# One unrolled run of 32 retention units, with the latent transposes moved into its last steps

## The chip, the cores and the metric

The kernel runs on one core of one Trainium2 chip, as one launch. The metric is the device time of the whole program in microseconds (us). A core has five engines with a program each: PE (TensorE: matrix products and transposes, with its weight loads PEld), ACT (ScalarE), DVE (VectorE), POOL (GpSimd) and SP (SyncE, which issues DMAs). They run side by side and meet only at semaphores: an instruction waits until a semaphore has reached a count, and adds to one when it is done. Each engine works through its own program in order.

## The reference

One transformer block over 1024 tokens of width 1024, all in 32-bit floats. Two groups of heads read the same normalised input, and their results are joined:

```python
h = rmsnorm(x, mix_norm_g[i])
z = h @ w_in[i]
rq, rk, rv, rg, c_q, c_kv, k_pe = jnp.split(z, IN_SPLITS, axis=-1)
ret = retention(rq.reshape(shp), rk.reshape(shp), rv.reshape(shp), rg, positions)
att = mla(c_q, c_kv, k_pe, positions, q_norm_g[i], w_uq[i], kv_norm_g[i], w_ukv[i])
x = x + jnp.concatenate([ret, att], axis=-1) @ w_o[i]
```

`retention` has 4 heads of width 128. In each, tokens are taken in order; a state (128x128) carries what earlier tokens left, decayed by a factor of the head. Its output is normalised over each head's 128 columns and multiplied by `silu(gate)`. `mla` is attention from two latents, `c_q` (256 columns) and `c_kv` (128 columns), and a shared rotated key `k_pe` (64 columns): the latents are normalised and multiplied by up-projections into 4 heads of queries, keys and values. A gated feed-forward part, a gated extra embedding and a last norm follow; the change does not touch them.

## The kernel before, in words

Every 32-bit product is made of three: each operand is split into a rounded high part (a copy on ACT, names ending in `_hi`) and a low part (a subtraction on DVE, `_lo`), and PE adds high x high, high x low and low x high (lines 204 to 206 in `product`, 669 in `three`). Tokens are taken as 8 tiles of 128.

Stage 1 (`pe_1` and its fellows) makes the normalised, transposed input HTH/HTL and the latents CKV, one 128x512 row block for each tile, which is ready before stage 2 begins.

Stage 2 (`pe_2`, `act_2`, `pool_2`, `dve_2`) is retention. A unit is one head and one tile: 32 units, in the order of heads. For a unit, PE makes the projection (24 products of 512 columns, L204 to L206), ACT copies it out with scale and silu (`z_out`, L521 and L522), DVE and POOL rotate queries and keys (L595; L548 and L549, `rot`), PE transposes both (L490, L491), ACT copies them (`qk_out`, L528), PE makes the scores (L496), DVE multiplies the decay in (`r_probs`, L608) and scales the query (`qd_out`, L601), PE makes output and new state (L506, L508, L509, `r_okv`), DVE takes statistics (L613), updates the state (L617, `r_state`) and aggregates (L621), POOL computes the reciprocal root (L559, L561, `gn_rstd`), DVE normalises (L624, `gn_rows`) and POOL multiplies the gate in (L564, `r_done`). These links are spread over steps: step s has unit s's projection, unit s-1's transposes, unit s-2's scores and unit s-3's output, so that the small products of older units stand behind a projection on PE. The 32 units are two passes of a hardware loop (`Fori`) over 16 units each; a pass has 16 steps with a projection and three without. Constants of a pass's two heads are copied into HCON by three small DVE copies at its head. Within the steps, ACT and DVE also split the weights of the next head (L179, L182) into one of two slots of the buffer WF; the slot that the last head has read is later CT.

Stage 3a (`pe_3a`, `act_3a`, `dve_3a`, `pool_3a`) makes what all attention heads share. PE transposes the 8 latent blocks (L768, 4 transposes each) into four PSUM banks in turn, ACT makes CT's high part (L697), DVE the low part (L723); up-projection weights are split (ACT L691 and L693, DVE L711 and L716; of head 0 ACT L805 and L806, DVE L810 and L812). Then, tile after tile, PE makes the rotated queries of all heads and the values (L669), DVE multiplies by the cosine and sine tables (L744), POOL adds (L756, L757), DVE splits (L732, L734), PE transposes the rotated queries (L789, `turn`), and ACT copies them to QRA (L705, `b_qr`).

Stage 3b goes head by head: `head_queries` and `head_keys` on PE (L669 again, 12 and 6 products of 512 columns), their high parts on ACT (`head_hi`, L840; L835 and L842 copy the rotated query), low parts on DVE (`head_lo`, L851, `a_lo`), then for each query tile scores (L880), mask and maximum on DVE (L954, L956), exponential on ACT (L921, which needs a table load first), transposes and values (L887, L896). Heads 0 to 2 are three passes of a loop; at the end of each the next head's queries and keys are made.

Nothing but the order of each engine's program, and the waits written in it, sets the order of work.

## Time and profile before

| what | value |
|---|---|
| time, median of 3 runs | 1305.94 us (1305.46 to 1308.83) |
| the profiled execution's own time | 1310.64 us |
| its span, first to last instruction | 1308.5 us |
| PE busy | 1254.4 us, 96% of the span |
| DVE, ACT, POOL busy | 55%, 37%, 37% |
| mean granted TensorE clock | 0.992 of full |

The span is the time between the first and the last instruction on the core in one profiled execution; about 2 us lie around it. A busy share is the time in which an engine has an instruction in work; it is a mean over all stages. The granted clock tells how fast TensorE was let run: 1.00 is its upper level (2.4 GHz), 0.50 its lower (1.2 GHz).

### The profile page before, as it was taken

Reading aid. Unit: us, or ns where it says so; the run is one execution under the profiler, and the core shown is the slowest. Engines: PE = TensorE matmul, PEld = TensorE weight load, DVE = VectorE, ACT = ScalarE, POOL = GpSimd, SP = SyncE. Lnnn points to the kernel's source line nnn. Section 1 sums busy time; section 2 is a strip of 40 time slices with the busy share of each in tenths; the row PEclk is TensorE's granted clock in tenths of the full one; section 3 lists DMA queues with packets and bytes.
Section 4 is the critical chain, followed back from the end, with each engine's and each line's share of the span. In section 5 each row is a group of like instructions: output and inputs, shape, how many; then the busy total and the mean of one; then the engine's idle time right before and its main releaser. Section 6 shows DMA issues by size and latency. Waiting matters only on the chain.

```text
span 1308.5 us, 17340 instructions
## 1 busy us (share of the span) xinstructions
PE 1254.4 (96%) x6052; PEld 1053.1 (80%) x6052; DVE 715.9 (55%) x1203; ACT 488.5 (37%) x896; POOL 482.2 (37%) x502
## 2 busy tenths in 40 slices
PE   6999989988999999999999999999999999899997
PEld 6888878877888788878888888888888778678886
DVE  3644444467665416844444554444488798764434
ACT  5732232235665304533333333333334334413422
POOL 2323433432000002463335554433587787600001
PEclk9999999989999999999999999999999999899999
DMA  6411110010011400053233323322554464330002
GB/s 205 135 33 50 33 48 32 0 41 1 1 63 67 145 1 1 1 153 114 80 89 121 121 82 121 117 80 85 177 169 153 161 209 145 113 113 1 1 33 96
DMA packets 101685, 110.80 MB, mean 85 GB/s; under 512 B 4849, under 2 KB 68721, under 8 KB 101617
## 3 DMA queue, kind: packets, MB, share of 16 engines
q1 hardware_dynamic: 101328, 109.38, 25.8%
q8 instruction: 41, 0.67, 0.2%
q10 hardware_dynamic: 288, 0.52, 0.1%
q14 instruction: 28, 0.22, 0.1%
HBM read 86.29 MB, written 23.59 MB: 84 GB/s over the span
## 4 chain that ended last, share of the span: by engine, by line
PE 69%; issue 13%; POOL 8%; DVE 4%; DMA 2%; ACT 2%; POOLq 0%; SPq 0%; ACTq 0%; DVEq 0%
PE PS L1532 10%; PE PS L1533 10%; PE PS L1531 10%; PE PS L204 3%; PE PS L205 3%; PE PS L206 3%; PE PS L880 3%; PE PS L896 3%; PE PS L2217 2%; PE PS L2216 2%; PE PS L2215 2%; PE PS L1863 2%; PE PS L1864 2%; PE PS L1865 2%; PE PS L2226 2%
## 5 line engine op out<-in xcount | busy, mean ns | idle before, releaser
L204 PE MATMUL PS<-WF,HTH 128*128 128x512 f32 (+1 forms) x448 | 177.3, 396 | 2.5 <-ACT X L338 1.8
L206 PE MATMUL PS<-WF,HTL 128*128 128x512 f32 (+1 forms) x448 | 173.7, 388 | 0.0
L205 PE MATMUL PS<-WF,HTH 128*128 128x512 f32 (+1 forms) x448 | 173.5, 387 | 0.0
L1252 DVE TENSOR_TENSOR X<-X,PS 128x512 f32<-128x512 f32 x172 | 110.7, 679 | 77.9 <-PE PS L206 52.6
L1531 PE MATMUL PS<-HTH,WF 128*128 128x512 f32 x336 | 130.8, 389 | 0.0
L1533 PE MATMUL PS<-HTH,WF 128*128 128x512 f32 x336 | 130.8, 389 | 0.0
L1532 PE MATMUL PS<-HTL,WF 128*128 128x512 f32 x336 | 130.8, 389 | 0.0
L1464 DVE TENSOR_TENSOR WF<-RAW,WF 128x512 fp32r<-128x512 f32 x63 | 69.5, 1105 | 81.9 <-ACT WF L1454 81.9
L1531 PE MATMUL PS<-WF 128*128 128x512 f32 x252 | 98.7, 392 | 2.7 <-issue 2.7
L204 PEld LDWEIGHTS PS<-WF,HTH 128*128 128x128 f32 x448 | 84.6, 189 | 17.8 <-issue 2.2
L1532 PE MATMUL PS<-WF 128*128 128x512 f32 x252 | 98.8, 392 | 0.0
L1533 PE MATMUL PS<-WF 128*128 128x512 f32 x252 | 98.8, 392 | 0.0
L206 PEld LDWEIGHTS PS<-WF,HTL 128*128 128x128 f32 x448 | 84.4, 188 | 16.3
L205 PEld LDWEIGHTS PS<-WF,HTH 128*128 128x128 f32 x448 | 84.6, 189 | 14.8
L1863 PE MATMUL PS<-HTH 128*128 128x512 f32 x200 | 78.2, 391 | 0.0
L1864 PE MATMUL PS<-HTL,HTH 128*128 128x512 f32 x200 | 77.9, 389 | 0.0
L1865 PE MATMUL PS<-HTH,HTL 128*128 128x512 f32 x200 | 77.9, 389 | 0.0
L217 POOL TENSOR_SCALAR ST<-ST 128x1 f32<-128x1 f32 x24 | 5.3, 223 | 190.4 <-ACT HTH L1244 112.6
L1672 POOL TENSOR_TENSOR TMP<-TMP 128x512 f32<-128x512 f32 x10 | 16.1, 1606 | 157.2 <-DVE TMP L1656 157.2
L1532 PEld LDWEIGHTS PS<-HTL,WF 128*128 128x128 f32 x336 | 63.1, 188 | 13.1
L1531 PEld LDWEIGHTS PS<-HTH,WF 128*128 128x128 f32 x336 | 63.1, 188 | 13.1
L1533 PEld LDWEIGHTS PS<-HTH,WF 128*128 128x128 f32 x336 | 63.1, 188 | 13.0
(254 smaller groups left out, 2814.2 us busy)
## 6 DMA issues: line engine op xcount, KB each, us to landing
hid<-TMP SPq DMA_DIRECT2D x74, 256.0 KB, 2.3
TMP<-hid SPq DMA_DIRECT2D x25, 512.0 KB, 4.1
RAW<-in_w_ffn_gate SPq DMA_DIRECT2D x22, 512.0 KB, 4.2
RAW<-in_w_ffn_up SPq DMA_DIRECT2D x22, 512.0 KB, 5.4
RAW<-in_w_ffn_down SPq DMA_DIRECT2D x22, 512.0 KB, 5.4
X<-in_x SPq DMA_DIRECT2D x16, 512.0 KB, 4.5
RAW<-in_w_in SPq DMA_DIRECT2D x32, 256.0 KB, 3.2
TAB<-hid SPq DMA_DIRECT2D x9, 512.0 KB, 4.9
```

Of the source, the lines that this page charges most:

```text
L204: nc.tensor.matmul(dst, HTH[:, k, tok], w_h, start=(k == 0), stop=False)
L205: nc.tensor.matmul(dst, HTH[:, k, tok], w_l, start=False, stop=False)
L206: last = nc.tensor.matmul(dst, HTL[:, k, tok], w_h, start=False, stop=(k == K - 1))
L880: last = nc.tensor.matmul(dst, a[:, tok], b[:, blk], start=(i == 0), stop=(i == 4))
L1252: nc.vector.tensor_tensor(x, x, src, ALU.add).then_inc(done, 1)
L1464: nc.vector.tensor_tensor(part(name, 1), part_raw(j, name), part(name, 0).bitcast(F32), ALU.subtract).then_inc(f_w_lo, 1)
L1531: nc.tensor.matmul(dst, w_h, m_h, start=(first and k == 0), stop=False, skip_group_check=True)
L1532: nc.tensor.matmul(dst, w_h, m_l, start=False, stop=False, skip_group_check=True)
L1533: last = nc.tensor.matmul(dst, w_l, m_h, start=False, stop=(k == 3), skip_group_check=True)
L1863: nc.tensor.matmul(dst, h_h, w_h, start=(q < 3 and k == 0), stop=False, skip_group_check=True)
L1864: nc.tensor.matmul(dst, h_h, w_l, start=False, stop=False, skip_group_check=True)
L1865: last = nc.tensor.matmul(dst, h_l, w_h, start=False, stop=(k == 1), skip_group_check=True)
```

## The change

**One run.** The loop of two passes over 16 units becomes straight code over 32 units (`NR`). Only three steps without a projection remain, at the end. HCON and its copies go; constants are read where they lie. The last weights that stage 2 splits (the first half of the output weights) are split by one copy and one subtraction of 1024 columns, in place of two each of 512 with a gain of one.

**Latents.** The eight latent transposes, their ACT copies and DVE subtractions move. PE makes latents 0 to 2 behind the last projection and ahead of the last unit's transposes, 3 and 4 ahead of the scores and the output of the last two steps, and 5 to 7 behind them. `LAT_BANK` names the PSUM bank of each. ACT copies 0 and 1 inside stage 2, the rest between the weight copies of stage 3a. DVE subtracts 0 and 1 ahead of the last unit's query scaling, 2 to 4 behind the aggregations of the last three units, and 5 to 7 among the weight subtractions.

**First head.** Head 0's query products go ahead of the last `turn` of stage 3a, and ACT's copies of them ahead of the last copy to QRA, into other banks than before for `turn`. For all heads the first copy of the rotated query moves behind the first key copy, and the scores of tiles 0 to 3 wait for the low part of the first half of the keys alone.

```diff
@@ -430,7 +430,6 @@
-        UNITS = 16
+        NR = HEADS * T
...
+        LAT_BANK = (7, 4, 5, 0, 1, 2, 3, 0)
+
+        def latents_turn(e, t):
+            if t == 0:
+                e.wait_ge(lat_rope, 5)
+                e.wait_ge(lat_rows, 2 * T)
+            elif t < 3:
+                e.wait_ge(z_out, 2 * (NR - 2 + t))
+            elif t == 3:
+                e.wait_ge(qk_out, NR)
+            elif t == 4:
+                e.wait_ge(r_probs, NR)
+            elif t == 5:
+                e.wait_ge(gn_rows, NR - 1)
+            elif t == 6:
+                e.wait_ge(r_state, NR)
+            else:
+                e.wait_ge(lat_lo, 4)
+            for k in range(4):
+                last = nc.tensor.transpose(PS[:, LAT_BANK[t], k * P:k * P + P], CKV[:, t, k * P:k * P + P], ident)
+            last.then_inc(lat_turned, 1)
+
+        def latents_hi(e, t):
+            if t == 0:
+                e.wait_ge(z_proj, NR)
+            e.wait_ge(lat_turned, t + 1)
+            nc.scalar.copy(CT[0][:, :, t * P:t * P + P],
+                           bank(LAT_BANK[t]).rearrange("p (k n) -> p k n", k=4)).then_inc(lat_hi, 1)
+
+        def latents_lo(e, t):
+            e.wait_ge(lat_hi, t + 1)
+            d = slice(t * P, t * P + P)
+            nc.vector.tensor_tensor(CT[1][:, :, d], bank(LAT_BANK[t]).rearrange("p (k n) -> p k n", k=4),
+                                    CT[0][:, :, d].bitcast(F32), ALU.subtract).then_inc(lat_lo, 1)
...
         def pe_2(e):
             e.wait_ge(ckv_out, 3 * T)
-            with e.Fori(0, HEADS * T // UNITS) as i:
-                B = i * UNITS
-                for s in range(UNITS + 3):
-                    if s < UNITS:
-                        if s % T == 0:
-
-                            e.wait_ge(w_lo, M_RET + 4 * (s // T + 1) + i * 8)
-                        e.wait_ge(z_out, B * 2 + 2 * max(0, s - 1))
-                        product(bank(4 + s % 2), s % T, 1 - s // T).then_inc(z_proj, 1)
...
+            for s in range(NR + 3):
+                if s < NR:
+                    if s % T == 0:
+                        e.wait_ge(w_lo, M_RET + 4 * (s // T + 1))
+                    if s >= 2:
+                        e.wait_ge(z_out, 2 * (s - 1))
+                    product(bank(4 + s % 2), s % T, 1 - s // T % 2).then_inc(z_proj, 1)
+                if s == NR:
+                    for t in range(3):
+                        latents_turn(e, t)
+                u = s - 1
+                if 0 <= u < NR:
+                    e.wait_ge(rot, 3 * u + 2)
+                    if u:
+                        e.wait_ge(qk_out, u)
+                    nc.tensor.transpose(PS[:, B_T, 0:P], Z(u)[:, 0:P], ident)
+                    nc.tensor.transpose(PS[:, B_T, P:2 * P], Z(u)[:, P:2 * P], ident).then_inc(qk_turned, 1)
+                if s > NR:
+                    latents_turn(e, s - NR + 2)
...
+            for s in range(NR + 1):
+                if s < NR:
+                    e.wait_ge(z_proj, s + 1)
...
+                    nc.scalar.activation(Z(s)[:, 3 * P:4 * P], b[:, 3 * P:4 * P], ACT.Silu, scale=r).then_inc(z_out, 1)
+                else:
+                    latents_hi(e, 0)
+                    latents_hi(e, 1)
...
+                    if head < HEADS - 1:
+                        mixed_hi(GK, head % 2, c, raw(c))
+                    else:
+                        granule_hi(e, head % 2, c, M_WO0 + c)
...
         def dve_2(e):
-            with e.Fori(0, HEADS * T // UNITS) as i:
-                B = i * UNITS
-                e.wait_ge(rot, B * 3)
-                e.wait_ge(r_state, B)
-                nc.vector.tensor_copy(HCON[:, 0:2], CST[:, bass.ds(i * 2 + C_KDEC, 2)]).then_inc(s_hcon, 1)
...
+            for s in range(NR + 3):
+                if s < NR:
...
+                if s == NR:
+                    latents_lo(e, 0)
+                    latents_lo(e, 1)
...
+                    nc.vector.bn_aggr(ST[:, 64:66], ST[:, 68:74]).then_inc(gn_stats, 1)
+                    if s >= NR:
+                        latents_lo(e, s - NR + 2)
+                    e.wait_ge(gn_rstd, u + 1)
...
         def act_3a(e):
+            latents_hi(e, 2)
             e.wait_ge(s_att, 64)
-            e.wait_ge(z_proj, NR)
             for k in range(2):
                 nc.scalar.copy(WR[0][:, k].rearrange("p (h n) -> p h n", h=HEADS),
                                all_heads(QK, HD, ROPE)[:, k]).then_inc(b_w, 1)
+            latents_hi(e, 3)
+            latents_hi(e, 4)
             nc.scalar.copy(WV[0].rearrange("p (h n) -> p h n", h=HEADS), all_heads(2 * HD, HD, HD)).then_inc(b_w, 1)
+            for t in range(5, T):
+                latents_hi(e, t)
             head_w_hi(e, 0)
-            for t in range(T):
-                e.wait_ge(lat_turned, t + 1)
-                nc.scalar.copy(CT[0][:, :, t * P:t * P + P],
-                               bank(t % 4).rearrange("p (k n) -> p k n", k=4)).then_inc(lat_hi, 1)
             for t in range(T + 2):
                 if t < T:
                     e.wait_ge(b_v, t + 1)
                     nc.scalar.copy(VALL[:, t], bank(4 + t % 2)).then_inc(b_v_out, 1)
+                if t == T + 1:
+                    head_hi(e, 0, 0)
                 if t >= 2:
                     e.wait_ge(b_turn, t - 1)
                     nc.scalar.copy(QRA[:, :, (t - 2) * P:(t - 1) * P],
-                                   bank((t - 2) % 4).rearrange("p (h n) -> p h n", h=HEADS)).then_inc(b_qr, 1)
+                                   bank(t % 4).rearrange("p (h n) -> p h n", h=HEADS)).then_inc(b_qr, 1)
 
         def dve_3a(e):
             for k in range(2):
@@ -712,16 +753,14 @@
                                         all_heads(QK, HD, ROPE)[:, k],
                                         WR[0][:, k].rearrange("p (h n) -> p h n", h=HEADS).bitcast(F32),
                                         ALU.subtract).then_inc(b_w_lo, 1)
+            latents_lo(e, 5)
             e.wait_ge(b_w, 3)
             nc.vector.tensor_tensor(WV[1].rearrange("p (h n) -> p h n", h=HEADS), all_heads(2 * HD, HD, HD),
                                     WV[0].rearrange("p (h n) -> p h n", h=HEADS).bitcast(F32),
                                     ALU.subtract).then_inc(b_w_lo, 1)
+            latents_lo(e, 6)
+            latents_lo(e, 7)
             head_w_lo(e, 0)
-            for t in range(T):
-                e.wait_ge(lat_hi, t + 1)
-                d = slice(t * P, t * P + P)
-                nc.vector.tensor_tensor(CT[1][:, :, d], bank(t % 4).rearrange("p (k n) -> p k n", k=4),
-                                        CT[0][:, :, d].bitcast(F32), ALU.subtract).then_inc(lat_lo, 1)
 
...
         def pe_3a(e):
+            for t in range(5, T):
+                latents_turn(e, t)
+            e.wait_ge(b_w_lo, 3)
             e.wait_ge(gn_rows, NR)
-            e.wait_ge(r_state, NR)
-            e.wait_ge(lat_rope, 5)
-            e.wait_ge(lat_rows, 2 * T)
-            for t in range(T):
-                if t >= 4:
-                    e.wait_ge(lat_lo, t - 3)
-                for k in range(4):
-                    last = nc.tensor.transpose(PS[:, t % 4, k * P:k * P + P], CKV[:, t, k * P:k * P + P], ident)
-                last.then_inc(lat_turned, 1)
-            e.wait_ge(b_w_lo, 3)
-            e.wait_ge(z_out, 2 * NR)
 
             def queries(t):
-                e.wait_ge(lat_lo, t + 1)
+                e.wait_ge(lat_lo, max(t + 1, 3))
                 if t >= 2:
...
                 for h in range(HEADS):
-                    last = nc.tensor.transpose(PS[:, t % 4, h * P:h * P + P], QS[t % 2][:, h * P:h * P + P], ident)
+                    last = nc.tensor.transpose(PS[:, (t + 2) % 4, h * P:h * P + P], QS[t % 2][:, h * P:h * P + P], ident)
...
             turn(T - 2)
+            e.wait_ge(b_qr, 6)
+            head_queries(e, 0, 0)
+            head_queries(e, 0, 1)
             turn(T - 1)
...
-            if part == 1:
-
-                nc.scalar.copy(QR[:, 0:2 * P], rotary(h, slice(0, 2 * P))).then_inc(a_qr, 1)
             for n in (2 * part, 2 * part + 1):
                 where, b = PLACES[n]
                 e.wait_ge(a_proj, h * 4 + n + 1)
                 blk = slice((b % 2) * HALF, (b % 2 + 1) * HALF)
                 nc.scalar.copy(where[0][:, blk], bank(b)).then_inc(a_hi, 1)
+                if n == 2:
+                    nc.scalar.copy(QR[:, 0:2 * P], rotary(h, slice(0, 2 * P))).then_inc(a_qr, 1)
             if part == 1:
                 nc.scalar.copy(QR[:, 2 * P:S], rotary(h, slice(2 * P, S))).then_inc(a_qr, 1)
...
         def pe_head(e, h, early, after):
             def scores(t):
-                if t == 0:
-                    e.wait_ge(a_lo, h * 4 + 4)
+                if t in (0, 4):
+                    e.wait_ge(a_lo, h * 4 + (4 if t else 3))
...
         def pe_3b(e):
             e.wait_ge(b_qr, T)
-            head_queries(e, 0, 0)
-            head_queries(e, 0, 1)
             head_keys(e, 0)
             with e.Fori(0, HEADS - 1) as h:
...
         def act_3b(e):
-            head_hi(e, 0, 0)
             head_hi(e, 0, 1)
```

How the change moves instructions on PE, first at the border between the two passes, that is between unit 15's last links and unit 16's projection. The names are lines of the kernel, the buffers they read and write, and the semaphores they wait for. Before:

```order
L494 REGISTER_ALU
L496 MATMUL PS<-TMP 128x128 [waits r_probs,qk_out]
L502 REGISTER_ALU [waits qd_out,r_probs]
L506 MATMUL PS<-TMP 128x128 [waits gn_rows,r_state,rot]
L508 MATMUL PS<-TMP 128x128
L509 MATMUL PS<-TMP,GB 128x128
L502 REGISTER_ALU [waits qd_out,r_probs]
L506 MATMUL PS<-TMP 128x128 [waits gn_rows,r_state,rot]
L508 MATMUL PS<-TMP 128x128
L509 MATMUL PS<-TMP,GB 128x128
L477 REGISTER_ALU
L477 COMPARE_AND_BRANCH
```

After:

```order
L526 MATMUL PS<-CST,TMP 128x128 [waits qk_out,rot]
L527 MATMUL PS<-CST,TMP 128x128
L535 MATMUL PS<-TMP 128x128 [waits r_probs,qk_out]
L547 MATMUL PS<-TMP 128x128 [waits r_state,rot,gn_rows,qd_out,r_probs]
L549 MATMUL PS<-TMP 128x128
L550 MATMUL PS<-TMP,GB 128x128
L204 MATMUL PS<-WF,HTH 128x512 [waits z_out,w_lo]
L205 MATMUL PS<-WF,HTH 128x512
L206 MATMUL PS<-WF,HTL 128x512
```

Before, the last scores and three outputs of a pass stand in a row with nothing between them, and a branch closes the pass; after, a unit's small products are followed by the next unit's projection.

The same engine at the end of retention. L768 before and L493 after are the latent transposes, four to a latent. Before:

```order
L506 MATMUL PS<-TMP 128x128 [waits gn_rows,r_state,rot]
L508 MATMUL PS<-TMP 128x128
L509 MATMUL PS<-TMP,GB 128x128
L477 REGISTER_ALU
L477 COMPARE_AND_BRANCH
L768 MATMUL PS<-CST,X 128x128 [waits lat_rope,lat_rows,r_state,gn_rows]
L768 MATMUL PS<-CST,X 128x128 x15
L768 MATMUL PS<-CST,X 128x128 [waits lat_lo]
L768 MATMUL PS<-CST,X 128x128 x3
```

After, from latent 1 to latent 3:

```order
L493 MATMUL PS<-CST,X 128x128 [waits z_out]
L493 MATMUL PS<-CST,X 128x128 x3
L493 MATMUL PS<-CST,X 128x128 [waits z_out]
L493 MATMUL PS<-CST,X 128x128 x3
L526 MATMUL PS<-CST,TMP 128x128 [waits qk_out,rot]
L527 MATMUL PS<-CST,TMP 128x128
L535 MATMUL PS<-TMP 128x128 [waits r_probs,qk_out]
L547 MATMUL PS<-TMP 128x128 [waits r_state,rot,gn_rows,qd_out,r_probs]
L549 MATMUL PS<-TMP 128x128
L550 MATMUL PS<-TMP,GB 128x128
L493 MATMUL PS<-CST,X 128x128 [waits qk_out]
L493 MATMUL PS<-CST,X 128x128 x3
```

All eight latents stood behind the last output and its normalised rows; now the first four stand ahead of or among the small products of the last units.

DVE at the same place. L624 before and L661 after are the normalisation, L601 and L633 the query scaling, L608 and L641 the decay. Before:

```order
L624 TENSOR_SCALAR TMP<-PS,ST 128x128 [waits r_done,gn_rstd]
L601 TENSOR_TENSOR TMP<-TMP,GB 128x128 [waits r_okv,qk_out]
L608 TENSOR_TENSOR TMP<-PS,CST 128x128 [waits r_okv,r_scores]
L613 BN_STATS ST<-PS 128x6 [waits r_okv]
L615 REGISTER_ALU [waits r_state]
L617 SCALAR_TENSOR_TENSOR TMP<-TMP,HCON,PS 128x128 [waits gn_stats]
L621 BN_AGGR ST<-ST 128x2
L624 TENSOR_SCALAR TMP<-PS,ST 128x128 [waits r_done,gn_rstd]
L608 TENSOR_TENSOR TMP<-PS,CST 128x128 [waits r_okv,r_scores]
L613 BN_STATS ST<-PS 128x6 [waits r_okv]
L615 REGISTER_ALU [waits r_state]
```

After:

```order
L661 TENSOR_SCALAR TMP<-PS,ST 128x128 [waits r_done,gn_rstd]
L506 TENSOR_TENSOR WF<-PS,WF 128x4x128 [waits lat_hi] x2
L633 TENSOR_TENSOR TMP<-TMP,GB 128x128 [waits r_okv,qk_out]
L641 TENSOR_TENSOR TMP<-PS,CST 128x128 [waits r_okv,r_scores]
L645 BN_STATS ST<-PS 128x6 [waits r_okv]
L651 SCALAR_TENSOR_TENSOR TMP<-TMP,CST,PS 128x128 [waits gn_stats,r_state]
L655 BN_AGGR ST<-ST 128x2
L506 TENSOR_TENSOR WF<-PS,WF 128x4x128 [waits lat_hi]
L661 TENSOR_SCALAR TMP<-PS,ST 128x128 [waits r_done,gn_rstd]
L641 TENSOR_TENSOR TMP<-PS,CST 128x128 [waits r_okv,r_scores]
L645 BN_STATS ST<-PS 128x6 [waits r_okv]
```

Two latent subtractions (L506) now stand between one unit's normalisation and the last unit's query scaling, and one stands between each aggregation and its normalisation.

## Rows read from the trace of the kernel before

**Rows 1.** Windows: busy us of each engine (count), granted clock, DMA share, GB/s.

```profile
62.00:150.00 88.00, 88.00 (x439) 73.91 (x440) 39.72 (x113) 24.98 (x54) 31.05 (x70) 1.00 0.14 39
...
164.00:172.00 8.00, 4.13 (x29) 3.43 (x29) 4.56 (x19) 0.84 (x3) 4.34 (x11) 1.00 0.23 65
...
286.00:288.00 2.00, 2.00 (x11) 2.00 (x10) 1.82 (x5) 1.25 (x3) 0.00 (x0) 0.50 0.00 0
```

**Rows 2.** Timeline of PE at the border of the passes: start, us, what, [idle before].

```profile
156.58 0.27 PE L490 MATMUL PS<-CST,TMP 128*128 128x128 f32 x1
...
163.17 0.27 PE L490 MATMUL PS<-CST,TMP 128*128 128x128 f32 x1
...
164.05 0.39 PE L509 MATMUL PS<-TMP,GB 128*128 128x128 f32 x2
...
171.56 0.39 PE L509 MATMUL PS<-TMP,GB 128*128 128x128 f32 x2
...
171.70 0.47 PE L204 MATMUL PS<-WF,HTH 128*128 128x512 f32 x1
...
182.71 0.27 PE L490 MATMUL PS<-CST,TMP 128*128 128x128 f32 x1
...
188.42 0.27 PE L490 MATMUL PS<-CST,TMP 128*128 128x128 f32 x1
...
194.35 0.28 PE L490 MATMUL PS<-CST,TMP 128*128 128x128 f32 x1
```

**Rows 3.** Timeline of DVE from the second pass's last units into stage 3a.

```profile
277.09 0.41 DVE L624 TENSOR_SCALAR TMP<-PS,ST 128x128 f32<-128x128 f32 x1 [1.15 <-POOL ST L561]
...
279.51 0.41 DVE L624 TENSOR_SCALAR TMP<-PS,ST 128x128 f32<-128x128 f32 x1 [0.93 <-POOL ST L561]
...
283.75 0.41 DVE L624 TENSOR_SCALAR TMP<-PS,ST 128x128 f32<-128x128 f32 x1 [0.93 <-POOL ST L561]
284.07 1.01 DVE L711 TENSOR_TENSOR WF<-RAW,WF 128x256 fp32r<-128x256 f32 x2
...
285.00 0.68 DVE L716 TENSOR_TENSOR WF<-RAW,WF 128x512 fp32r<-128x512 f32 x1
...
285.61 0.41 DVE L810 TENSOR_TENSOR WF<-RAW,WF 128x256 fp32r<-128x256 f32 x1
...
286.14 1.38 DVE L723 TENSOR_TENSOR WF<-PS,WF 128x512 fp32r<-128x512 f32 x2
```

**Rows 4.** Timeline where stage 3a's products begin.

```profile
284.21 6.37 PE L768 MATMUL PS<-CST,X 128*128 128x128 f32 x32 [2.50 <-DVE TMP L624]
...
290.34 4.47 PE L669 MATMUL PS<-WF 128*128 128x256 f32 x27
...
292.06 1.45 DVE L744 TENSOR_TENSOR TMP<-PS,TAB 128x256 f32<-128x256 f32 x4
```

**Rows 5.** Timeline from the second last turn to head 0's third scores.

```profile
305.40 0.66 PE L789 MATMUL PS<-CST,TMP 128*128 128x128 f32 x4 [0.53 <-DVE TMP L734]
...
308.49 4.38 PE L669 MATMUL PS<-WF 128*128 128x512 f32 x18 [0.67 <-ACT HTH L705]
...
315.97 0.37 ACT L921 ACTIVATE TMP<-PS,ST 128x128 f32<-128x128 f32 x1 [0.45 <-DVE ST L959]
...
316.49 0.79 PE L880 MATMUL PS<-HTL 128*128 128x384 f32 x3 [0.66 <-ACT TMP L921]
```

**Rows 6.** Groups of ACT from 308.4 to 316: xcount | busy us, mean ns.

```profile
L840 ACT CAST HTL<-PS 128x512 fp32r<-128x512 f32 x4 | 2.3, 587 | 2.5 <-PE PS L669 2.5
L921 ACT ACT_TABLE_LOAD x1 | 1.3, 1283 | 0.0
L842 ACT CAST WF<-HTH 128x768 fp32r<-128x768 f32 x1 | 0.8, 835 | 0.0
...
L835 ACT CAST WF<-HTH 128x256 fp32r<-128x256 f32 x1 | 0.4, 407 | 0.0
```

**Rows 7.** Waits of PEld from 318 to 430: us in total, times, longest.

```profile
PEld PS L880 <- ACT WF L842: 0.6, 2, 0.3
```

247 lines of the change are left out of this document (115 added, 132 removed).

## The prediction

> **What bounds the kernel now.** I read the windows first. PE is in work for 88.00 of 88 us inside a pass of the retention loop [rows 1], so inside a pass nothing but PE's own work counts, and the change takes none of that away. The places to look at are those where PE has a hole. In the eight microseconds between the passes it works 4.13 of 8.00 [rows 1]. The second look was the timeline of each hole. Between the passes, the last small products of units 13 to 15 stand with nothing to fill the waits: the last regular step ends behind the L509 at 164.05, and the next projection starts at 171.70 [rows 2]. At the end of the second pass the same chain runs once more, now paced by DVE and POOL (each normalisation L624 waits about 1 us for POOL's root [rows 3]); only behind the last of them, at 284.21, do the latent transposes start, and the first query product follows at 290.34 [rows 4]. The third hole is head 0's start: the last turns, its queries, its keys, ACT's copies and a table load stand in one line up to the exponential at 315.97 [rows 5, 6].
>
> **The border of the passes.** A regular step lasts 6.59 us (156.58 to 163.17). The start of the second pass shows its parts, since there links are missing: two bare projections from 171.70 to 182.71, 11.01 or 5.51 each; projection and transposes 5.71 (182.71 to 188.42), so transposes 0.20; with scores 5.93 (to 194.35), so scores 0.22; the rest, 0.66, is the output [rows 2]. A projection starts 0.14 behind the start of the L509 ahead of it (171.56 to 171.70). Without the border, unit 16's projection would have started at 164.05 + 0.14 = 164.19, so 7.51 us earlier. The drained links don't vanish: one pair of transposes, two scores and three outputs move behind projections, 0.20 + 0.44 + 1.98 = 2.62. **Gain 4.9 us.** Since the projections that follow cover DVE's and POOL's chain in every other step of the loop, I see nothing that would be late in place of it; the bounds are 4.5 and 5.2, the scatter of reading such starts. HCON's three copies and the second pass's table loads lie beside projections and are worth nothing. The larger output-weight copies are off the path for the same reason: PE needs these weights only in stage 4.
>
> **The drain and the latents.** I follow DVE, in the times of the old second pass. Up to the normalisation at 277.09 nothing changes. Two latent subtractions then stand ahead of the last unit's query scaling: 1.38 for two [rows 3]. Behind them wait the decay, hence PE's next scores and output, hence all that follows on DVE: **a loss of 1.38 in the chain.** PE's first three latents cost nothing; they stand where PE waits for POOL's rotation. Each later subtraction, 0.69, stands between an aggregation and its normalisation, where DVE idles 0.93 for POOL [rows 3], and is hidden there. If that cover were gone, three times 0.69 would be added. So the last normalisation starts at 283.75 + 1.38 = 285.13. From there the old distances hold: weight subtractions start 0.32 later, at 285.45, take 0.93 (284.07 to 285.00), then latent 5 takes 0.69, and the value weights 0.68, done at 287.75. That is the last thing that the first query product waits for: about 287.8, against 290.34, **2.5 earlier.** PE's latents 5 to 7 need the last normalised rows but one and the last state, and end around 285, so they are not late. DVE goes on: from the value weights' start at 287.07, 0.61 (285.00 to 285.61), two latents 1.38, head 0's weights 0.53 (285.61 to 286.14): it takes the first query product at 289.6, against 292.06 [rows 3, 4]. **2.4 earlier** is the shift of all that follows, since the products, turns and splits of stage 3a are as before.
>
> **Head 0.** The second last turn moves from 305.40 to 303.0. Its four transposes take 0.45; the twelve query products that now follow take 2.75 (18 take 4.38 with the last one's tail [rows 5]), so they end at 306.2, and the last turn at 306.65. ACT first copies the second half of the queries (0.59 [rows 6], from 306.45), then the last QRA copy, another 0.59: the keys may start at 307.7. They started at 308.49 + 2.75 = 311.24. So 3.5 earlier; what is now queued behind the query copies is the QRA copy, and it costs the keys 0.6 that it did not cost before. Then ACT has four copies, 0.59 + 0.41 + 0.59 + 0.83, and the table load, 1.28 [rows 6], and starts 0.9 behind the first key product: 307.7 + 0.9 + 2.42 + 1.28 = 312.3 for the exponential, against 315.97. Scores and maximum are ready ahead of it, since they need one low part now. The third scores wait for this exponential, as they did at 316.49 [rows 5]. **3.7 earlier** here. For the heads after the first, narrower waits can give 0.6 at most, all that PE waited there for the rotated query's copy [rows 7]; the copy order keeps ACT's end, so I take nothing.
>
> **The clock.** In the drain before, the granted clock falls, and the transposes run at 0.50 [rows 1]: 32 take 6.37 [rows 4], while between the passes, with PE about half busy, it stays at 1.00 [rows 1]. After, the drain has more PE work (latents among the links), but there remains a hole of some 2.8 us ahead of the first query product (285.0 to 287.8), with little work ahead of it. So I expect the fall to come there, later than before, and to cover query products where it covered transposes. The bounds: nothing, if the clock holds; and 4.5, if all 27 products of the first three tiles, 4.47 us [rows 4], took twice that. I take 1.6, a spell that covers half of them and lets some of their delay hide behind DVE.
>
> The Trainium skill ("TensorE: Matmul & The Clock Gate", section on oscillation) has the rule that gaps between bursts of products send the clock to its lower level, so that the next burst begins cold. By that rule the 1.6 is sure; by the 1.00 between the passes it might be nothing, and the sum 1.6 better. The trace has both.
>
> **The sum.** 4.9 + 3.7 - 1.6 = 7.0 us. From the profiled execution's 1310.64 that gives 1303.6. The median of the runs lies 4.7 below that execution, and the same 7.0 from 1305.94 gives **1298.9 us**. Behind head 0's third scores all is unchanged in order and in work, and every transfer there is released by work that moves along, so I let the gain reach the end.
>
> **Rivals.**
> *The clock holds.* The added latents keep PE busy enough. For it: 1.00 between the passes. Against: ahead of the low transposes stood a hole of 2.50 [rows 4], and one of 2.8 is left. Gain 4.9 + 3.7 = 8.6: 1297.3.
> *The clock stays low for longer,* to the end of the first three tiles and through some latents too: 3 in place of 1.6, gain 5.6: 1300.3.
> *The border's gain is eaten.* The 7.5 us between the passes gave weights, DMAs and DVE time to catch up; in a straight run head 2's weights could be late, as a new wait in place of the old. The price is at most the 4.9, and it leaves 2.1: 1303.8, no change to measure. Against it: the border of heads 0 and 1 lies inside the first pass, and PE works all of 88 us there [rows 1].
> *Slower: straight code is delivered too slowly.* Half of stage 2 ran from code that the pass before had already used; now each of the 32 steps is new code on PE. If delivery stretched steps 16 to 31, they would turn the gain of 7.0 around from 0.44 a step on (6.59 to 7.03), and at 0.7 a step the time is 1305.94 - 7.0 + 11.2 = 1310.1. Against it: the first pass ran code that was new too, and its step at 156.58 to 163.17 is not longer than that sum of parts read from the second pass [rows 2].
>
> The Trainium skill ("Runtime: NRT & Kernel Launch", section on instruction fetch) says that straight code is fetched ahead and hidden, while a taken branch can stall. By its second half the loop's end would cost more than I count, and the gain be larger; the trace shows 0.14 between the L509 and the projection across the branch, so no stall on PE.
>
> **How the numbers follow.** The likeliest case (clock low for one spell, gain 6 to 8) gets 0.52; the clock holds 0.22; low for longer 0.12; the border's gain eaten, or something as large elsewhere, 0.09; slower 0.05. A measurement of this kernel tells about 0.3%, 3.9 us, from no change: faster means below 1302.0. The first three cases are faster, with a little from the fourth, 0.87; same 0.08; slower 0.05. The range reaches over the first three cases with their bounds: from 1296.3, the clock holding and 0.6 from the later heads with some scatter of the medians, to 1301.6, the long spell and the lower bound at the border. Left out are 0.14 and a little at the lower end.
>
> **What would show it.** The profile after should have: unit 16's projection about 0.14 behind the last small product ahead of it, and no hole between 160 and 180; at the end, normalisations that come 1.4 later relative to the last projection than before, and the first query product 2.5 us nearer to the last projection than before; the granted clock at 0.50 in a stretch that holds query products; head 0's exponential directly behind its table load. I am wrong if steps in the middle last longer than 6.59, if a wait for weights stands at head 2's or 3's first projection, or if a later wait of PE grew by what was won, which would show as an equal distance from 172 to the end of the span.

## The result and the profile after

After the change the time is 1295.82 us (median of 4 runs, 1294.58 to 1300.8) against 1306.31 beside it (4 runs): 10.5 faster by the medians. The ratio, 0.9904 with a 95% interval of 0.9883 to 0.9926, stands for 12.5 (9.7 to 15.3). The changed kernel run again gave 1296.69 and 0.9895 (0.9870 to 0.9919). The kernel before lay at medians of 1309.2 to 1310.9 in the later comparisons, over 67 runs. None of these was below 1307.0, and three of its first four were; why is open. The prediction had the direction; 1295.82 is 0.5 below its range. The profiled execution of the changed kernel took 1300.8 (span 1299.0, granted clock 0.991).

The timeline of PE after, where the border of the passes was (columns as in [rows 2]):

```profile
162.25 0.27 PE L526 MATMUL PS<-CST,TMP 128*128 128x128 f32 x1
...
163.14 0.39 PE L550 MATMUL PS<-TMP,GB 128*128 128x128 f32 x2
163.28 0.48 PE L204 MATMUL PS<-WF,HTH 128*128 128x512 f32 x1
```

Windows after, as in [rows 1]: one pass's stretch, the old border, the rest of the projections, then the end of retention.

```profile
74.00:162.00 88.00, 88.00 (x449) 74.20 (x448) 38.50 (x115) 22.94 (x53) 34.72 (x78) 1.00 0.14 41
162.00:172.00 10.00, 10.00 (x55) 8.52 (x54) 4.02 (x15) 3.43 (x8) 3.61 (x9) 1.00 0.19 54
172.00:262.00 90.00, 90.00 (x466) 76.09 (x465) 38.96 (x117) 22.06 (x52) 37.41 (x82) 1.00 0.08 24
279.50:282.00 2.50, 0.10 (x1) 0.10 (x1) 2.50 (x6) 1.11 (x4) 0.56 (x1) 1.00 0.00 0
...
284.00:286.00 2.00, 2.00 (x8) 1.75 (x8) 1.22 (x5) 0.30 (x1) 1.04 (x3) 0.50 0.00 0
```

Unit 16's projection (L204 at 163.28) starts 0.14 behind the start of unit 12's last small product (L550 at 163.14), and the hole of [rows 1] is gone. The other hole is still there: PE works 0.10 of 2.50 us ahead of the query products, and the clock falls behind it, inside them.

The timeline of DVE after, which answers to [rows 3] (L661 is the normalisation, L506 the latent subtraction, L752 and L758 the rotary and value weights):

```profile
271.25 0.41 DVE L661 TENSOR_SCALAR TMP<-PS,ST 128x128 f32<-128x128 f32 x1 [1.08 <-POOL ST L605]
271.58 1.28 DVE L506 TENSOR_TENSOR WF<-PS,WF 128x512 fp32r<-128x512 f32 x2
...
278.30 0.66 DVE L506 TENSOR_TENSOR WF<-PS,WF 128x512 fp32r<-128x512 f32 x1
279.31 0.41 DVE L661 TENSOR_SCALAR TMP<-PS,ST 128x128 f32<-128x128 f32 x1 [0.36 <-POOL ST L605]
279.64 1.01 DVE L752 TENSOR_TENSOR WF<-RAW,WF 128x256 fp32r<-128x256 f32 x2
280.57 0.68 DVE L506 TENSOR_TENSOR WF<-PS,WF 128x512 fp32r<-128x512 f32 x1
281.17 0.67 DVE L758 TENSOR_TENSOR WF<-RAW,WF 128x512 fp32r<-128x512 f32 x1
```

And of PE after, from there to head 0's third scores, answering to [rows 4, 5] (L708 are the query, key and value products, L820 the turns):

```profile
277.69 1.75 PE L493 MATMUL PS<-CST,X 128*128 128x128 f32 x12 [0.33 <-DVE TMP L661]
281.90 6.03 PE L708 MATMUL PS<-WF 128*128 128x256 f32 x27 [2.47 <-DVE WF L758]
...
298.13 0.66 PE L820 MATMUL PS<-CST,TMP 128*128 128x128 f32 x4 [0.53 <-DVE TMP L773]
298.54 3.01 PE L708 MATMUL PS<-WF 128*128 128x512 f32 x12
301.39 0.60 PE L820 MATMUL PS<-CST,TMP 128*128 128x128 f32 x4
302.72 1.66 PE L708 MATMUL PS<-WF 128*128 128x512 f32 x6 [0.73 <-ACT HTH L746]
...
307.65 0.79 PE L913 MATMUL PS<-HTL 128*128 128x384 f32 x3 [1.04 <-ACT TMP L954]
```

ACT's timeline after, at head 0:

```profile
302.07 0.59 ACT L746 CAST HTH<-PS 128x512 fp32r<-128x512 f32 x1
303.72 0.59 ACT L871 CAST HTL<-PS 128x512 fp32r<-128x512 f32 x1 [1.06 <-PE PS L708]
...
305.85 1.28 ACT L954 ACT_TABLE_LOAD   x1
307.14 0.37 ACT L954 ACTIVATE TMP<-PS,ST 128x128 f32<-128x128 f32 x1
```

The 27 products of three tiles took 6.03 where they took 4.47 [rows 4]: that is the predicted spell of low clock, and it cost about 1.5. The exponential stands directly behind its table load, and the third scores wait for it.

To compare profiles I cut the span at four marks that every version has: the first and the last of the 32 projections, the first query product, and head 0's first exponential. Distances are differences of starts in us; "low" says where the clock fell in these three stretches; behind the exponential every profile has low spells.

| profile | projections | to first query product | to exponential | low |
|---|---|---|---|---|
| before | 205.42 | 22.96 | 25.6 | end of retention |
| before, second profile | 207.22 | 22.18 | 25.7 | border and end |
| before, end filled | 205.39 | 21.73 | 27.1 | head 0's products |
| written out | 207.39 | 22.15 | 25.7 | border and end |
| written out, again | 208.50 | 23.65 | 25.6 | border and end |
| written out, border filled | 205.59 | 23.84 | 25.6 | end |
| written out, both drains filled | 205.60 | 21.83 | 25.8 | nowhere |
| border alone | 200.59 | 22.81 | 25.8 | end |
| no head 0 | 200.59 | 20.30 | 27.1 | head 0's products |
| after | 200.59 | 20.27 | 25.2 | query products |
| after, again | 200.59 | 20.30 | 25.2 | query products |
| after, hole filled | 200.59 | 20.29 | 23.9 | nowhere |
| after, VectorE spread | 200.59 | 19.45 | 26.1 | end and query products |
| after, spread and filled | 200.59 | 19.07 | 24.7 | nowhere |

The timed runs differ in their mean granted clock. I call (1 - clock) x span the clock loss of a run. A straight line through all 162 runs, with one offset for each kernel, gives 0.70 us of time for each us of loss (standard error 0.04); its offsets, the times at no loss, are good to 0.6 or so.

| kernel | median us | ratio to before (95%) | mean loss | time at no loss |
|---|---|---|---|---|
| before (67 runs) | 1309.19 to 1310.94 | | 12.7 | 1301.5 |
| before, as an experiment | 1309.92 | 1.0003 (0.9993, 1.0014) | 12.8 | 1300.9 |
| before, end filled | 1307.62 | 0.9977 (0.9965, 0.9989) | 8.5 | 1301.7 |
| written out | 1308.36 | 0.9987 (0.9975, 1.0000) | 12.4 | 1299.7 |
| written out, again | 1308.23 | 0.9983 (0.9969, 0.9998) | 13.1 | 1299.2 |
| written out, border filled | 1305.45 | 0.9961 (0.9948, 0.9974) | 9.6 | 1299.1 |
| written out, both filled | 1304.56 | 0.9968 (0.9956, 0.9981) | 6.5 | 1299.9 |
| border alone | 1302.67 | 0.9938 (0.9914, 0.9962) | 11.7 | 1294.6 |
| no head 0 | 1298.13 | 0.9911 (0.9884, 0.9938) | 7.6 | 1293.3 |
| after, again | 1296.69 | 0.9895 (0.9870, 0.9919) | 8.2 | 1291.5 |
| after, VectorE spread | 1297.71 | 0.9906 (0.9889, 0.9924) | 9.3 | 1291.3 |
| after, hole filled | 1294.63 | 0.9882 (0.9858, 0.9905) | 5.2 | 1291.2 |
| after, spread and filled | 1293.67 | 0.9876 (0.9861, 0.9892) | 3.6 | 1290.9 |

### The profile page after: what moved, and what is told of

Read it like the earlier page. It is cut to its first block, busy times and chain, and to the rows that moved or that the text cites. A ratio compares the mean times of both kernels' runs of the same rounds, so it can differ in the third digit from the quotient of the medians.

```text
span 1299.0 us, 16923 instructions
## 1 busy us (share of the span) xinstructions
PE 1253.7 (97%) x6052; PEld 1052.9 (81%) x6052; DVE 714.4 (55%) x1193; ACT 482.7 (37%) x889; POOL 486.0 (37%) x502
## 3 DMA queue, kind: packets, MB, share of 16 engines
q1 hardware_dynamic: 101328, 109.38, 25.8%
## 4 chain that ended last, share of the span: by engine, by line
PE 74%; issue 9%; POOL 9%; DVE 3%; DMA 2%; ACT 2%; SPq 0%; POOLq 0%; ACTq 0%; DVEq 0%
PE PS L1561 10%; PE PS L1562 10%; PE PS L1563 10%; PE PS L204 4%; PE PS L206 4%; PE PS L205 4%; PE PS L913 3%; PE PS L1893 3%; PE PS L1895 3%; PE PS L1894 3%; PE PS L929 3%; PE PS L2247 2%; PE PS L2245 2%; PE PS L2246 2%; PE PS L708 2%
## 5 line engine op out<-in xcount | busy, mean ns | idle before, releaser
L204 PE MATMUL PS<-WF,HTH 128*128 128x512 f32 (+1 forms) x448 | 177.6, 396 | 2.2 <-ACT X L338 1.5
L204 PEld LDWEIGHTS PS<-WF,HTH 128*128 128x128 f32 x448 | 84.8, 189 | 17.6 <-ACT X L338 1.9
L561 ACT ACTIVATE TMP<-PS,ST 128x384 f32<-128x384 f32 x32 | 18.6, 580 | 152.5 <-PE PS L206 152.5
L1561 PEld LDWEIGHTS PS<-HTH,WF 128*128 128x128 f32 x336 | 63.1, 188 | 13.1
```

Source lines behind the costliest of these rows:

```text
L204: nc.tensor.matmul(dst, HTH[:, k, tok], w_h, start=(k == 0), stop=False)
L1561: nc.tensor.matmul(dst, w_h, m_h, start=(first and k == 0), stop=False, skip_group_check=True)
```

## The experiments

**The changed kernel again** (no edit).

> The changed kernel once more, unaltered, in five rounds. Theory 1 (my sum is right but for the clock): the structural gain is 4.9 at the border and 3.7 at the end, 8.6 us together, and what the first timing showed above that is scatter of clock spells in both kernels; the gain is 8 to 9 us here. Theory 2 (a term is missing): 10.5 us or more again, and then some place behind head 0's first scores must be shorter by 2 us or more. In the profile, 27 query and value products that take about 6.0 us mean the clock was low there, 4.5 that it held.

It took 1296.69, with the distances of the first profile (200.59, 20.30, 25.2). The gain repeats; beside a kernel before at 1310.9 it is 14.2 by the medians and 13.8 by the ratio. The first theory, 8 to 9, is out. Of the second, the profiles do not show the shorter place: from the exponential to the end it is 990.7 us here, 991.9 in the first profile after, 992.5 and 987.9 in the two of before.

**The border alone:** latents and head 0 as before, retention as one run (without HCON's copies, as after).

```diff
             for s in range(NR + 3):
...
-                if s == NR:
-                    for t in range(3):
-                        latents_turn(e, t)
...
```

> Only the border is taken out: one straight run of 32 units, the latents and head 0 as before the change. Theory 1: faster by 4.9 us (4.5 to 5.2), unit 16's projection 0.14 behind the last small product, all distances behind the last projection as before. Theory 2 (the missing gain is in the straight code itself, for instance in the loop's own cost): more than 6 us.

1302.67. The projections are 4.83 closer (205.42 to 200.59), and the rest of the path to the exponential is as before (22.81, 25.8). The ratio gives 0.0062 of 1310, 8.1 us (5.0 to 11.3): more than 4.83. Written-out code (below) has some 1.9 of the excess.

**Without the edits to head 0** (ACT's copies and the narrower waits put back too).

```diff
-            e.wait_ge(b_qr, 6)
-            head_queries(e, 0, 0)
-            head_queries(e, 0, 1)
             turn(T - 1)
...
```

> The change without its head 0 part: query products behind the last turn, rotated query copied first, scores wait for all low parts, as before; border and latents as after. My working gave the head 0 part 1.3 us (3.7 less 2.4). Theory 1: slower than the changed kernel by 1.3 us. Rival: narrower waits also help heads 1 to 3, then up to 1.9 us; or the part is worth nothing, and the time is that of the changed kernel.

1298.13. PE's timeline shows the same hole of 2.47 and no fall behind it; the clock fell later, and the 18 query and key products took 5.97 where they took 4.38 [rows 5]:

```profile
282.08 4.49 PE L708 MATMUL PS<-WF 128*128 128x256 f32 x27 [2.47 <-DVE WF L756]
...
300.10 5.97 PE L708 MATMUL PS<-WF 128*128 128x512 f32 x18 [0.68 <-ACT HTH L744]
```

So the hole of 2.47 alone does not settle where the spell comes; here it came behind a wait of 0.68. Head 0's edits are worth 1.4 by medians here, 1.8 by times at no loss.

**The hole filled:** 20 idle transposes of loaded latents into bank 7, which nobody reads again, ahead of the first query product. Work is added, none left out.

```diff
+            for t in range(5):
+                for k in range(4):
+                    nc.tensor.transpose(PS[:, 7, k * P:k * P + P], CKV[:, t, k * P:k * P + P], ident)
             e.wait_ge(b_w_lo, 3)
```

> The changed kernel with 20 idle transposes of latents on PE ahead of the first query product (their output is never read), some 2.2 us of work in a hole of 2.5 us. Clock theory: the granted clock stays at 1.00 through the query products, 27 of them take 4.5 us in place of 6.0, and the time falls by up to 1.6 us, less in the mean if the clock held in many runs without it. Rival (a spell there costs nothing, its delay is hidden behind DVE): no change. If the idle work is late: slower by some tenths.

1294.63. PE's timeline, and the windows of the filler and of the query products behind it:

```profile
279.75 2.35 PE L803 MATMUL PS<-CST,X 128*128 128x128 f32 x20
282.39 4.47 PE L708 MATMUL PS<-WF 128*128 128x256 f32 x27 [0.29 <-DVE WF L758]
```

```profile
280.00:282.40 2.40, 2.11 (x21) 1.87 (x19) 2.40 (x6) 1.09 (x4) 0.57 (x1) 1.00 0.00 0
282.40:287.00 4.60, 4.55 (x28) 3.81 (x29) 4.33 (x11) 1.27 (x3) 1.77 (x4) 1.00 0.00 0
```

The same products at a held clock take 4.47 again, and the exponential comes 1.3 earlier (23.9 for 25.2). The Trainium skill ("TensorE: Matmul & The Clock Gate", section on oscillation) puts the low clock down to gaps between bursts. One profile could be luck, but the profiles of all versions agree: with the hole at the end of retention left open, a low spell starts in that drain or in the first products behind it in nine of ten, and with idle transposes in it in none of four. By the medians the filled version is 2.1 below the changed kernel run again, though the two intervals overlap.

**The kernel before, written out:** the loop of two passes unrolled on PE, ACT, POOL and DVE alike, drains and HCON kept, run twice.

```diff
-            with e.Fori(0, HEADS * T // UNITS) as i:
+            for i in range(HEADS * T // UNITS):
```

> The kernel before with its loop written out as straight code, both drains and HCON kept. The border alone gave 8.3 us between medians where I had 4.9. Theory A (hole and clock: the drain at the border costs its 4.9 us of waiting, and in many executions also a fall of the clock that slows the projections behind it): the time is that of before within 0.3%, and the hole of 7.5 us between 164 and 172 is still there. Theory B (the loop itself costs, by register waits or the branch): faster than before by 2 to 3 us.

> The kernel before with its loop of two passes written out and both drains kept, a second time. If written-out code is worth the 1.7 us that its first ratio (0.9987, interval 0.9975 to 1.0000) left possible: again 0.998 to 0.999, with an interval below 1. If that was scatter: 1.000 within 0.001, and the loop's own machinery costs nothing that can be measured. Projections as far apart as in the loop either way; a spell of low clock at the border makes first to last projection 207, none 205.4.

1308.36 and 1308.23, each some 2 us below before (0.9987 and 0.9983, the first interval touching 1; by times at no loss 1.2 to 2.5). The prediction had not priced this. No distance shows it: 207.39, 22.15, 25.7 in the first profile here against 207.22, 22.18, 25.7 in the loop's second, and the second profile here is longer (208.50, 23.65, 25.6). Nor does the time ahead of the first projection: it is 61.1 to 62.0 in the loop's three profiles and 60.1 to 62.3 in the eleven written out. The first showed a spell of low clock at the border, which cost 2.0 there (207.39 against 205.42), and so did that second profile of before (below): the spell isn't due to the loop's being written out.

**Written out, with the border filled:** 12, 5 and 10 idle transposes behind the three links that lack a projection.

```diff
+                    if i == 0 and s >= UNITS:
+                        e.wait_ge(lat_rope, 5)
+                        e.wait_ge(lat_rows, 2 * T)
+                        for k in range((12, 5, 10)[s - UNITS]):
+                            nc.tensor.transpose(PS[:, 7, (k % 4) * P:(k % 4) * P + P],
+                                                CKV[:, k // 4, (k % 4) * P:(k % 4) * P + P], ident)
```

> The same straight code with 27 idle transposes (never read) in the holes of the border's drain, 12 ahead of the last unit's transposes, 5 ahead of its scores, 10 ahead of its output, some 3 us of work where PE waited 3.8; the waits themselves stay. Theory A: faster than the straight code without them by 2 to 3 us in the mean, with a higher mean granted clock, though no dependent work comes sooner. Theory B: no change, or slower by tenths where idle work is late.

1305.45, some 3 below written out alone. The path to the exponential is no shorter in sum (205.59, 23.84, 25.6, the first without a spell, the second with a long one); the mean loss fell from 12.4 to 9.6.

**Before, with 20 idle transposes ahead of the latents at the end** (the lines of the filled hole, at the head of `pe_3a`, behind the waits for the loads of the latents).

> The kernel before with 20 idle transposes (never read) on PE ahead of its latent transposes, in the hole of 2.5 us at 281.7 to 284.2. Clock theory: the latents then run at 1.00, 32 take about 5.5 us (DVE's 0.69 each) in place of 6.4, the first query product comes 0.9 us sooner, and what follows is not slowed; faster by 1 to 2 us. Rival (the low clock in the drain of before costs nothing, since ACT and DVE set the pace there): no change.

1307.62, 3.0 below before by the ratio (2.4 by the medians), with 21.73 in place of 22.96 to the first query product: the low clock among the transposes of [rows 1] cost 1.2 there. In this profile a later spell, in head 0's products, took that back (27.1 to the exponential for 25.6); the gain is one of the mean over runs, where the loss is 8.5 for 12.7.

**VectorE's subtractions spread:** latents 0 and 1 and the weights each into one wait for the root, so that the first query product comes sooner. ACT's copy of the value weights moves ahead of latents 3 and 4, and the first query product waits for two latents in place of three.

```diff
+                    if s == NR - 1:
+                        latents_lo(e, 0)
+                    elif s == NR:
+                        latents_lo(e, 1)
+                    elif s == NR + 1:
+                        rotary_lo(e)
+                    elif s == NR + 2:
+                        values_lo(e)
...
```

> The changed kernel with DVE's low parts in another order: latent 0 and 1, the rotary weights and the value weights each in one of the four holes between aggregation and normalisation, none ahead of the last unit's query scaling; latents 2 to 7 behind the last normalisation. My step says that two subtractions in the chain cost 1.38 us: the last normalisation comes 1.4 sooner, the first query product 1.5 to 2 sooner, the first rotated product of DVE about 1.1 sooner, and the time falls by about 1.1 us against the changed kernel, or by up to 2.5 if the shorter hole also keeps the clock. Rival (DVE's work is the same and only moves): no change.

1297.71, no gain, although the first query product did come 0.8 sooner (19.45), half of what was expected. PE's timeline shows what ate that; a hole of 2.33 is left, and a spell from the hole on stretched the 27 products to 6.86:

```profile
280.40 1.12 PE L493 MATMUL PS<-CST,X 128*128 128x128 f32 x4 [2.33 <-DVE WF L506]
281.17 6.86 PE L711 MATMUL PS<-WF 128*128 128x256 f32 x27
```

The last normalisation came 0.7 sooner (17.01 behind the last projection for 17.68) and not 1.4. POOL's timeline shows a part of the rest. Its addition ahead of the root, which takes 0.19 beside a latent subtraction in the profile after (first line), takes 0.55 beside that of the value weights here (second line; 0.28 beside the rotary ones):

```profile
278.46 0.19 POOL L603 TENSOR_TENSOR ST<-ST,GNE 128x1 f32<-128x1 f32 x1 [0.29 <-DVE ST L655]
277.53 0.55 POOL L603 TENSOR_TENSOR ST<-ST,GNE 128x1 f32<-128x1 f32 x1 [0.29 <-DVE ST L652]
```

So a wait that DVE idles through was not free for every piece of work put into it.

**Both drains filled, written out** (the two fillers above together).

> Units, latents and head 0 as before the change, written straight, with idle transposes in both drains (27 between the halves, 20 ahead of the latent transposes). If what the change gained beyond its path is the clock in the two drains: the low-clock spell of about 6.8 us at 282 to 290 is gone, the time is about 1303.5 (2 below the version filled between the halves alone), and it stands 8 to 9 above the changed kernel with its one hole filled, which is the border's 4.8 plus latents and head 0. If straight code has a gain of its own: near 1301. If filling is worth nothing: 1305.5 or more.

1304.56, 1.1 above what the first theory expected, and 9.9 above the changed kernel with its hole filled, where 8 to 9 was expected. In ratios the second filler added nothing to the first (0.9968 against 0.9961), although the mean loss fell from 9.6 to 6.5. The 1301 of straight code's own gain did not come either, but the version it was reckoned from was written out already. The windows of its old border and of its end:

```profile
162.00:175.00 13.00, 11.84 (x79) 10.20 (x78) 6.20 (x26) 1.14 (x4) 6.01 (x15) 1.00 0.14 42
280.00:286.00 6.00, 5.06 (x44) 4.48 (x42) 4.71 (x13) 2.05 (x4) 1.98 (x5) 1.00 0.00 0
286.00:292.00 6.00, 6.00 (x41) 4.98 (x39) 5.63 (x13) 3.52 (x6) 1.65 (x4) 1.00 0.00 0
```

The clock held in this profile up to the exponential and far beyond. It and the changed kernel with its hole filled are thus a pair without low clock from the first projection to the exponential: 253.2 against 244.8, 8.4 apart, and 8.7 by times at no loss.

**The kernel before, unaltered.**

> The kernel before, unaltered. It gives the scatter of one profile of it against another: first to last projection 205.4, then 22.9, then 25.7 to head 0's first exponential if the clock falls for the two short spells again; 22 or less and 25 to 26 if it falls elsewhere. Ratio 1.000 within 0.0015. Low spells of 17 to 24 us in all if the two drains draw them, under 10 if these were chance in the one profile.

Ratio 1.0003. This second profile differs from the first where it had seemed safe. The timeline of PE at the border, and its window:

```profile
167.54 0.77 PE L496 MATMUL PS<-TMP 128*128 128x128 f32 x2 [0.76 <-DVE TMP L608]
168.10 0.75 PE L506 MATMUL PS<-TMP 128*128 128x128 f32 x2
...
171.51 0.63 PE L509 MATMUL PS<-TMP,GB 128*128 128x128 f32 x2
171.79 0.77 PE L204 MATMUL PS<-WF,HTH 128*128 128x512 f32 x1
```

```profile
167.00:174.00 7.00, 5.64 (x19) 4.95 (x20) 3.64 (x15) 0.00 (x0) 3.58 (x9) 0.51 0.00 0
```

The same links as in [rows 2] run at 0.51, and the projections are 207.22 apart, not 205.42. The 1.00 between the passes of [rows 1] was one draw.

**Spread and filled:** the spread version with 20 idle transposes ahead of the last latent.

> The changed kernel with VectorE's weight and latent subtractions spread over the waits for the root, and 20 idle transposes in the hole that is left ahead of the last latent. If the spread work was right and only the low clock ate it (6.8 us low, 26.0 to the exponential): last projection to first query product 19.5, then 23.9, so 0.8 less than the changed kernel filled, and 1294 or a little less. If the spread itself costs something: 1295 to 1297.

1293.67, the lowest median, 3 below the changed kernel and 1.0 below the one with its hole filled; from that one the interval does not tell it apart. PE's timeline:

```profile
277.88 2.35 PE L808 MATMUL PS<-CST,X 128*128 128x128 f32 x20
280.37 0.66 PE L493 MATMUL PS<-CST,X 128*128 128x128 f32 x4
280.78 3.06 PE L711 MATMUL PS<-WF 128*128 128x256 f32 x18
284.05 1.65 PE L711 MATMUL PS<-WF 128*128 128x256 f32 x9 [0.21 <-DVE TMP L789]
286.09 0.66 PE L829 MATMUL PS<-CST,TMP 128*128 128x128 f32 x4 [0.39 <-DVE TMP L779]
```

The 18 products keep their full rate; the first comes 19.07 behind the last projection, but the exponential 24.7 behind it, so 0.4 of the 1.2 is left: now the third tile and the first turn wait for DVE (0.21 and 0.39), which does latents 2 to 7 in a row ahead of the rotation.

## Why the prediction was right or wrong

**The border: right.** 4.83 against 4.9; no step stretched, nothing came late in its place. The rival that eats the gain and the one with slow delivery of straight code are out: PE works all 88 us of the pass, all 10 of the old border and all 90 behind it.

**The drain: right in order, too large by 0.9.** The two subtractions ahead of the last query scaling took 1.28, and the last normalisation stands 1.31 further from the last projection (283.75 - 267.38 = 16.37 before, 279.31 - 261.63 = 17.68 after; 1.38 predicted). The single ones are hidden: the wait for POOL's root is 0.36 where it was 0.93. The value weights release the first query product, 2.69 nearer to the last projection (2.5 predicted). But some 1.1 of it is not path: with the clock held in both it is 1.54 (21.83 to 20.29). I had read the latents' transposes at the low clock of [rows 1] as part of the path, so the credit for that spell sits in this term, and the clock's term holds the charge alone.

**Head 0: right in order, 0.5 too small.** With the clock held its part is 1.8 (25.8 to 23.9) and not 1.3. The QRA copy did stand ahead of the keys.

**The clock: this step failed.** I predicted a spell behind the hole, inside the query products, and it came there, in both profiles of the changed kernel: 1.5 on the products, 1.3 on the way to the exponential (25.2 against 23.9). What was wrong is the sign of the term, -1.6. I charged the new spell in full against one profile of before, as though before lost nothing beyond what that profile showed. Over its runs before loses 12.7 us of clock, the changed kernel 8.3; at 0.70 each, the term is **+3.1**. So the case of a held clock, 8.6, on which the good end of the range rested, was no bound. The prediction's word "sure" for the spell was too strong as well: behind the same hole the clock held in the profile without the edits to head 0.

The sign is shown, by the losses and by the gains from filling; where the 3.1 lies is not. Before had a spell at the border in three of the five profiles with that drain unfilled (the second of before, both written out; not the first of before nor the one filled at the end alone), and after never. By the distances, spells cost the old order 1.4 at the border (mean of these five: 0, 0, 1.8, 2.0, 3.1) and 1.1 at the end (mean of the six with the old latents and no filler there), and they cost the changed kernel 1.3. That is +1.2 up to the exponential. The other 1.9 would lie in the later stages, where the order is the same and every profile has spells. Nor is it the border alone: with only that gone the mean loss is 11.7, and it is 7.6 to 9.3 in the versions with the latents moved and no filler.

**A term that was missing: 1.9.** Written-out code is faster than the loop by some 2 us, in two comparisons whose intervals reach up to 1.0000 and 0.9998. The Trainium skill ("Runtime: NRT & Kernel Launch", section on instruction fetch) says that a taken branch can stall on the fetch of its target; that is the half of the rule which I set aside because PE shows 0.14 across the branch. No row shows a stall, neither on PE nor in the distances, so the place of these 2 us stays open.

**The sum by what was measured:** border 4.8, latents 1.5, head 0 1.8, written-out code 1.9, clock 3.1 (by the line through all runs): 13.1. By times at no loss the first four are 10.2 (1301.4, the mean of the three loop versions, to 1291.2), step by step 1.9 (to 1299.5), 4.9 (to 1294.6), 1.3 (to 1293.3), 2.1. The ratios give 12.6 to 13.8 of 1310. Against the predicted 7.0 that is +4.7 from the clock, +1.9 from the code, +0.5 from head 0, -0.9 from the latents and -0.1 from the border. With the old spell's 1.1 counted where it belongs, the forecast of the clock was -0.5 and that of the latents 1.3. The medians of the first four runs each give only 10.5, since before came out at 1306.3 there and 3 to 4 higher later. The clock in those four runs is not known, so nothing here shows the cause.

The upper end of the range was also summed too high: the long spell and 4.5 at the border give 1300.7, not 1301.6. The rival with the clock held (8.6) gave the nearest time, 1297.3, for a wrong reason: the clock did fall. As a statement on the path alone it was good: 8.4 to 8.7 with both clocks held and written-out code on both sides.

## What to carry to other kernels

A drain costs twice: its chain, which the timeline shows, and a chance of a spell of low clock on what follows, which a single profile shows or not by luck (at this border in three profiles of five). So price the clock from the mean granted clock of many runs on both sides, and never charge the new hole without crediting the old one. Where a hole ahead of a burst can't be closed (here 2.3 to 2.5 us), some twenty idle transposes in it are cheap to try: alone they gave 2 to 3 us here, a second filler on top of a first gave none by the ratio, and with them the spread subtractions, worth nothing before, had the lowest median.

## What the runs showed of the hardware that was not expected

- The same hole of 2.47 us ahead of the same products was followed by a low clock in the profile after (27 products in 6.03) and by a held one in that without the edits to head 0 (4.49), and the border of the unaltered kernel before ran at 1.00 in one profile and at 0.51 in another: whether the clock falls differs from one run to the next.
- Idle 128x128 transposes of fp32 kept the granted clock at 1.00 through a drain: at the end of retention a spell started there in none of four profiles with them and in nine of ten without, at the border in none of two and in three of five.
- A small POOL addition (128x1) took 0.55 us beside one VectorE subtraction and 0.19 beside another of the same size, so work put into VectorE's idle time lengthened the wait that it was to fill.
- Unrolling the loop of two passes, with no change in order or drains, gave ratios of 0.9987 and 0.9983, and no view shows where.
